# Attention sums with P as the fixed operand, one copy out of PSUM, and log-sum loads moved into the attention phase

## What was changed

P's transpose becomes the fixed operand of the sums and V the moving one, so the bank holds queries on partitions and can be stored as it is. The buffer of the turned output, its four transposes and ScalarE's copy go; VectorE copies the bank to the store rows, after the masks of a step and before its copy of P. ScalarE issues the store one pair earlier than before. Eleven of the twelve loads of maxima and denominators are issued in the phase, each once the stores that it reads have landed; the last is issued where all twelve were.

```diff
-    turn_o_at = {units[4 * i].q + 8: i for i in range(N_TASK)}
...
-        p_o = pb("c_p_o", [P, 4, P])
+        p_o = pb("c_p_o", [P, CH])
...  # SyncE
+                lse_at = {}
+                for g in range(3):
+                    of = [i for i, x in enumerate(tasks) if x.g == g]
+                    for n in range(3 if g == 0 else 4):
+                        last = of[4 * n + 3] if g == 0 else of[-1]
+                        lse_at.setdefault(last_unit(last).q // 2 + 7 + (2 * n if g else 0), []).append((g, 4 * n, last))
...
+                    for g, t, last in lse_at.get(s, ()):
+                        for k in range(2):
+                            sp.wait_ge(og_out[k], 16 * ((last - k) // 2 + 1))
+                        late_lse(g, t)
...  # ScalarE
-                def o_evac(i):
-                    act.wait_ge(pv_done, last_unit(i).u + 1)
...
-                    nc.scalar.copy(oT[:, :, :], p_o[:, :, :]).then_inc(o_evacd, 1)
...
-                    if q in turn_o_at:
-                        ends_copy(turn_o_at[q])
-                    if q - 2 in turn_o_at:
-                        o_store(turn_o_at[q - 2])
+                    if q - 2 in sum_at and sum_at[q - 2][1].c == 3:
+                        ends_copy(sum_at[q - 2][1].i)
+                        o_store(sum_at[q - 2][1].i)
...  # VectorE
-                    V.tensor_copy(og[:, i % 2, 0:CH], p_qk[:, :]).then_inc(o_moved, 1)
+                    V.tensor_copy(og[:, i % 2, 0:CH], p_o[:, :]).then_inc(o_evacd, 1)
...
-                    for x in score_at.get(q, ())[0:1]:
+                    for x in score_at.get(q, ()):
                         mask_and_max(x)
-                    if q in turn_o_at:
-                        o_move(turn_o_at[q])
-                    for x in score_at.get(q, ())[1:2]:
-                        mask_and_max(x)
+                    if q in sum_at and sum_at[q][1].c == 3:
+                        o_evac(sum_at[q][1].i)
...  # TensorE
-                    for b in ((1,) if near else (0, 1)):
-                        n = x.i if b else tasks[x.i].prev
-                        for h in range(2):
-                            cols = slice((2 * x.c + h) * HD, (2 * x.c + h + 1) * HD)
-                            last = nc.tensor.matmul(p_o[HD * h:HD * (h + 1), x.c, :], v[:, n % KEPT, cols],
-                                                    pT[:, x.u % 2, 2 * h + b, :], start=(b == 1 if near else b == 0),
-                                                    stop=(b == 1))
+                    for h in range(2):
+                        cols = slice((2 * x.c + h) * HD, (2 * x.c + h + 1) * HD)
+                        for b in ((1,) if near else (0, 1)):
+                            n = x.i if b else tasks[x.i].prev
+                            last = nc.tensor.matmul(p_o[:, cols], pT[:, x.u % 2, 2 * h + b, :], v[:, n % KEPT, cols],
+                                                    start=(b == 1 if near else b == 0), stop=(b == 1))
...
-                    if q in turn_o_at:
-                        transposes(turn_o_at[q], 2)
...  # loads after the phase
-        def load_lse():
-            for t in range(0, NT, 4):
-                for g in range(3):
-                    sp.dma_start(lse[:, t:t + 4, g, :], OG[:, g, CH:].rearrange("(t p) c -> p t c", p=P)[:, t:t + 4, :]
-                                 ).then_inc(lse_in, 16)
+        def load_lse(g, t):
+            sp.dma_start(lse[:, t:t + 4, g, :], OG[:, g, CH:].rearrange("(t p) c -> p t c", p=P)[:, t:t + 4, :]
+                         ).then_inc(lse_in, 16)
...
-            load_lse()
+            load_lse(0, NT - 4)
```

More of the change, by code:

```diff
@@ L212, in plan_phase @@
         sb("m_weights", [P, (160160 - 147872) // 4])
-        B["og"], B["ends"], B["oT"] = sb("c_og", [P, 2, OG_W]), sb("c_ends", [P, 4, 2 * NH]), sb("c_oT", [P, 4, P])
+        B["og"], B["ends"] = sb("c_og", [P, 2, OG_W]), sb("c_ends", [P, 4, 2 * NH])
     return B
@@ L450, in project @@
     turn_q_at = {units[4 * i].q - 6: i for i in range(N_TASK)}
-    turn_o_at = {units[4 * i].q + 8: i for i in range(N_TASK)}
     turn_kd_at = {at + 2: n for n, at in t_at.items()}
-    turn_at = sorted((q, place, (i, a)) for a, place, of in ((1, 5, turn_k_at), (0, 5, turn_q_at), (2, 1, turn_o_at),
-                                                          (3, 3, turn_kd_at)) for q, i in of.items())
+    turn_at = sorted((q, place, (i, a)) for a, place, of in ((1, 5, turn_k_at), (0, 5, turn_q_at), (2, 3, turn_kd_at)) for q, i in of.items())
     tqk_no = {what: n + 1 for n, (_, _, what) in enumerate(turn_at)}
-    turned_first = {what: [sum(1 for i, a in tqk_no if a == kind and tqk_no[i, a] < n) for kind in range(4)]
+    turned_first = {what: [sum(1 for i, a in tqk_no if a == kind and tqk_no[i, a] < n) for kind in range(3)]
                     for what, n in tqk_no.items()}
@@ L479, in project @@
         key_of = lambda u: early_keys[key_at[u]] if u < units_early else ck[:, key_at[u], :]
-        qk, v, qT, kT, sm, pT, og, ends, oT = [B[k] for k in ("qk", "v", "qT", "kT", "sm", "pT", "og", "ends", "oT")]
+        qk, v, qT, kT, sm, pT, og, ends = [B[k] for k in ("qk", "v", "qT", "kT", "sm", "pT", "og", "ends")]
         sb("m_projection", [P, (186656 - 24992) // 4])
@@ L540, in project @@
         pt_done, pv_done, o_evacd, o_turned = sem("c_pt_done"), sem("c_pv_done"), sem("c_o_evacd"), sem("c_o_turned")
-        pt_evacd, o_moved = [sem("c_pt_evacd_act"), sem("c_pt_evacd_dve")], sem("c_o_moved")
+        pt_evacd = [sem("c_pt_evacd_act"), sem("c_pt_evacd_dve")]
         turns_ = sem("c_turns")
@@ L554, in attention_over @@
             eng.wait_ge(o_turned, N_TASK)
-            eng.wait_ge(o_moved, N_TASK)
+            eng.wait_ge(o_evacd, N_TASK)
             for k in range(2):
@@ L853, in _ @@
                     block_load_at.setdefault(form_over[n % NFORM], []).append(k)
-                SP_END = max(LATE // 2 + 6, *qk_load_at, *v_load_at) + 1
-                late_tail, late_tile, late_main = ending.sync(sp)
+                lse_at = {}
[4 more added lines that the diff above has]
+                        lse_at.setdefault(last_unit(last).q // 2 + 7 + (2 * n if g else 0), []).append((g, 4 * n, last))
+                SP_END = max(LATE // 2 + 6, *qk_load_at, *v_load_at, *lse_at) + 1
+                late_tail, late_tile, late_main, late_lse = ending.sync(sp)
                 sp.dma_start(lnw[:, :], A["ln_w"]).then_inc(const_in, 16)
@@ L1132, in o_store @@
                     act.wait_ge(o_turned, i + 1)
-                    act.wait_ge(o_moved, i + 1)
+                    act.wait_ge(o_evacd, i + 1)
                     act.dma_start(rows_in(tasks[i], OG[:, tasks[i].g, :]), og[:, i % 2, :]).then_inc(og_out[i % 2], 16)
@@ L1165, in kd_evac @@
                 def kd_evac(n):
-                    act.wait_ge(tqk_done, tqk_no[n, 3])
+                    act.wait_ge(tqk_done, tqk_no[n, 2])
                     if n >= 1:
@@ L1193, in attend @@
                 def attend(q):
-                    if q in sum_at and sum_at[q][1].c == 3:
-                        o_evac(sum_at[q][1].i)
                     if q in turn_kd_at:
@@ L1447, in q_evac, with o_evac @@
                     V.tensor_copy(qT[:, i % 2, :, :], p_qk[:, :].rearrange("p (c k) -> p c k", c=4)).then_inc(q_evacd, 1)
-                def o_move(i):
-                    dve.wait_ge(tqk_done, tqk_no[i, 2])
+                def o_evac(i):
+                    dve.wait_ge(pv_done, last_unit(i).u + 1)
+                    if i == 0:
+                        dve.wait_ge(mm_done, NSLOT)
                     if i >= 2:
                         dve.wait_ge(og_out[i % 2], 16 * (i // 2))
-                    V.tensor_copy(og[:, i % 2, 0:CH], p_qk[:, :]).then_inc(o_moved, 1)
+                    V.tensor_copy(og[:, i % 2, 0:CH], p_o[:, :]).then_inc(o_evacd, 1)
                 def mask_and_max(x):
@@ L1715, in transposes @@
                 def transposes(i, a):
-                    for done, n in zip((q_evacd, k_evacd, o_moved, kd_evacd), turned_first[i, a]):
+                    for done, n in zip((q_evacd, k_evacd, kd_evacd), turned_first[i, a]):
                         if n:
@@ L1720, in transposes @@
                         pe.wait_ge(h_dve, N_CONV)
-                    if a == 3:
+                    if a == 2:
                         pe.wait_ge(keyed_g, i + 1)
@@ L1725, in transposes @@
                     else:
[L1726 to L1729, removed]
+                        pe.wait_ge(qk_in[i % 2], 32 * (i // 2) + 32)
                         for c in range(4):
-                            y = oT[:, c, :] if a == 2 else qk[:, i % 4, a, c * P:(c + 1) * P]
-                            last = nc.tensor.transpose(p_qk[:, c * P:(c + 1) * P], y, ident[:, :])
+                            last = nc.tensor.transpose(p_qk[:, c * P:(c + 1) * P], qk[:, i % 4, a, c * P:(c + 1) * P], ident[:, :])
                     last.then_inc(tqk_done, 1)
@@ L1858, in attend @@
```

(6 more changed lines are left out.)

## The program it belongs to

```python
# HEADS_PER_GROUP = 8, HEAD_DIM = 64, SEQ = 2048, BAND_BLOCK = 128, three groups with dilation 1, 4 and 16
s = jnp.einsum('bnqhd,bnkhd->bnhqk', qb, kk).astype(jnp.float32)   # 128 queries against own and previous block
s = jnp.where(mask[None, :, None], s, -jnp.inf)
m = jnp.max(s, axis=-1, keepdims=True)
p = jnp.exp(s - m)
den = jnp.sum(p, axis=-1, keepdims=True)
o = jnp.einsum('bnhqk,bnkhd->bnqhd', p / den, vv.astype(jnp.float32))
lse = (m + jnp.log(den))[..., 0]
...
w = jax.nn.softmax(jnp.stack(lses, axis=0), axis=0)                # over the three groups
comb = jnp.einsum('gbsh,gbshd->bshd', w, o)
```

## Baseline

| | us |
|---|---|
| time, median of 3 runs | 2387.86 (2382.49 to 2400.88) |
| profiled execution, its own time | 2381.88 |
| profiled execution, span | 2380.1 |

### Its profile

One profiled execution on the slowest core, in us unless ns is written; L12 is line 12 of the kernel. 1 busy time (PEld: TensorE's weight loads), 2 busy tenths in 40 slices (PEclk: granted clock), 3 DMA queues, 4 the chain that ended last, 5 costly groups with the idle time before them and its releaser, 6 DMA issues. The chain is left out here.

```text
span 2380.1 us, 36205 instructions
## 1 busy us (share of the span) xinstructions
PE 2281.7 (96%) x12996; PEld 1840.0 (77%) x12996; DVE 1699.8 (71%) x3313; ACT 805.8 (34%) x1705; POOL 299.4 (13%) x487
## 2 busy tenths in 40 slices
PE   7999999979999999999999999889999899999998
PEld 5788878767788888888878887668778636888887
DVE  6756668757685688888868887788888758556663
ACT  5332222112224422121122233776777524122121
POOL 1000012212210012222221210111111000000000
PEclk9999999999999999999999999999999999999999
DMA  8999999999996667878787888766555397434431
GB/s 263 254 278 333 280 276 271 258 248 272 289 276 211 205 190 225 276 253 276 240 264 226 264 293 300 226 228 204 166 192 177 127 319 297 186 117 162 165 146 65
DMA packets 271184, 553.40 MB, mean 233 GB/s; under 512 B 33392, under 2 KB 60480, under 8 KB 268896
## 3 DMA queue, kind: packets, MB, share of 16 engines
q1 hardware_dynamic: 200688, 358.77, 44.2%
q0 software_dynamic: 58000, 166.36, 26.9%
q10 hardware_dynamic: 12320, 25.96, 3.0%
HBM read 442.60 MB, written 191.50 MB: 266 GB/s over the span
## 5 line engine op out<-in xcount | busy, mean ns | idle before, releaser
L1663 PE MATMUL b_acc<-b_whi,a_hi 128*128 128x512 f32 x1792 | 707.0, 395 | 14.9 <-DVE b_wlo L1319 7.3
L1664 PE MATMUL b_acc<-b_wlo,a_hi 128*128 128x512 f32 x1792 | 701.4, 391 | 0.0
L1665 PE MATMUL b_acc<-b_whi,a_lo 128*128 128x512 f32 x1792 | 701.3, 391 | 0.0
L1069 ACT CAST b_whi<-b_w 128x2048 fp32r<-128x2048 f32 (+1 forms) x127 | 228.8, 1802 | 528.3 <-PE b_acc L1665 369.2
L1663 PEld LDWEIGHTS b_acc<-b_whi,a_hi 128*128 128x128 f32 x1792 | 338.9, 189 | 88.8 <-issue 9.4
L1665 PEld LDWEIGHTS b_acc<-b_whi,a_lo 128*128 128x128 f32 x1792 | 338.6, 189 | 71.2
L1664 PEld LDWEIGHTS b_acc<-b_wlo,a_hi 128*128 128x128 f32 x1792 | 339.0, 189 | 69.2
L1319 DVE TENSOR_TENSOR b_wlo<-b_w,b_whi 128x2048 fp32r<-128x2048 f32 (+1 forms) x127 | 273.1, 2151 | 92.2 <-ACT b_whi L1069 92.1
L1113 ACT ACTIVATE c_sm<-c_sm,c_ends 128x256 f32<-128x256 f32 (+1 forms) x384 | 172.5, 454 | 16.6 <-DVE c_ends L1467 16.1
L1467 DVE CUSTOM_DVE_ANT_0 c_sm<-c_p_s,c_mask 128x256 f32<-128x256 f32 (+1 forms) x384 | 120.4, 361 | 36.6 <-PE c_p_s L1752 35.3
L981 POOL DMA_DIRECT2D a_x<-tm x188 | 108.1, 586 | 259.0 <-DVE sT L1433 182.0
(11 more groups left out here) (374 smaller groups left out, 3491.3 us busy)
## 6 DMA issues: line engine op xcount, KB each, us to landing
b_w<-t SPq DMA_DIRECT2D x64, 1024.0 KB, 8.0
t<-in_w_in POOLq DMA_DIRECT2D x48, 1024.0 KB, 11.2
b_w<-in_w_in SPq DMA_DIRECT2D x47, 1024.0 KB, 7.8
a_x<-tm POOLq DMA_DIRECT2D x167, 256.0 KB, 7.1
tm<-b_st SPq DMA_DIRECT2D x128, 256.0 KB, 7.3
b_ck<-in_cache_kv_w POOLq DMA_DIRECT2D x96, 256.0 KB, 4.8
c_qk<-tm SPq DMA_DIRECT2D x96, 256.0 KB, 3.3
t<-t POOLq DMA_DIRECT2D x16, 1024.0 KB, 12.7
```

The costliest lines, as they stand in the source:

```text
L1069: nc.scalar.copy(whi[:, b % HI_RING, part, 0:w], w_raw[:, k, part, 0:w]).then_inc(w_hi, 1)
L1663: nc.tensor.matmul(out, stat_hi, mov_hi, start=first, stop=False)
L1664: nc.tensor.matmul(out, stat_hi, mov_lo, start=False, stop=False)
L1665: return nc.tensor.matmul(out, stat_lo, mov_hi, start=False, stop=last)
```

## Timing with the edit

Change in run time: +0.69%.

| | before | changed |
|---|---|---|
| time, median of 11 runs, us | 2391.5 (2381.27 to 2400.88) | 2405.71 (2400.2 to 2414.33) |
| ratio of the runs to those of before | | 1.0069, 95% interval 1.005 to 1.0089 |
| profiled execution, its own time, us | 2381.88 | 2412.64 |
| profiled execution, span, us | 2380.1 | 2410.9 |

The change costs 0.69%, about 16.5 us by the ratio (the medians differ by 14.2 us). The two profiled executions are 31 us apart because that of before lies 10 us under its median and that of the changed kernel 7 us over its own; so I read durations and distances inside the traces, and take the size of the effect from the ratio.

A forecast was written before the change was run, and what follows sets the result against it. The prediction took TensorE to bound the attention phase from about 1600 us. From 2388 us it added 18 for the phase and took off 9 for the log-sum loads and 3 for the last store: 2394 us, range 2355 to 2418 us.

The forecast's parts named there:

- within 1%: Whole kernel: time within 1% of the kernel before, chance 0.55; faster by over 1% 0.22, slower by over 1% 0.23.
- TensorE was said to bound the phase: Attention phase from about 1600 us: TensorE sets the pace, and the change acts on its stream in both directions.
- The beat was said to be that of the load: Sums with P fixed: 128-column loads fill the array and start about 110 ns apart, so halving the moving side doesn't help.
- The sums were sized at 132 us against 90: Sums on TensorE: 1200 instructions at 110 ns take 132 us against 90, 42 us more.
- the transposes at 33 us less: TensorE in the attention phase: 192 transposes of the turned output go, some 33 us less busy time.
- The 60 us that the prediction named as the most: Sums in the attention phase: the stream without pipeline ends gains up to 60 us by them.
- 42 or 30: Sums on TensorE: 42 us more at 110 ns each, taken as 30 us more because gaps hide part.
- 28 to 33 us: Transposes removed from TensorE's stream: 33 us less as busy rows, only about 28 us without pipeline ends.
- The phase was to be 18 us longer: Attention phase: sums against transposes, net of slack in the early tasks, estimated at 18 us more.
- 9 us behind the phase: SyncE behind the phase: eleven of twelve log-sum loads leave, 12 us of issue, of which TensorE's work lets about 9 through.
- The last store was to come 3 us earlier: End of the attention phase: its last store comes some 3 us earlier, counted as 3 us less time.

## Looking back

### Why the prediction was right in its direction, and which steps missed

The kernel got slower by 0.69% (interval 0.5 to 0.89%), 16.5 us; 6 us slower was forecast, and within 1% was called most likely. The main cause: with P as the fixed operand every load of the sums is 128 columns wide instead of 64, and the loads set the beat. In the changed kernel the loads of the sums start 111 ns apart, against a beat of 56 ns before, and 1200 sums keep TensorE busy for 162 us, against 90 us. With V fixed again, nothing turned back and all else as changed they start 55 ns apart, 90 us in all, and the kernel takes 36 us less, 0.8% under the kernel before. With only half of P fixed, still one head at a time, they start 57 ns apart and the kernel is as fast, at 0.9918 of the time before. With P fixed and the moving side doubled to 128 columns the time stayed, at 1.0062 of that before against 1.0069.

- TensorE was said to bound the phase from about 1600 us. The runs bear it out: with the whole change but for the moved loads, the sums keep step with the kernel before until about 1618 us (the 301st starts 136.7 against 136.6 us after the first), and from there to the last they fall behind by 19 us, while VectorE and ScalarE have no more work than before.
- The beat was said to be that of the load, about 110 ns, read from one group of four instructions with operands of the same widths elsewhere in the trace. It was 111 ns. The Trainium skill, page "TensorE: Matmul & The Clock Gate", section "LDWEIGHTS (loading the stationary operand)", gives a load's time as its columns divided by 1.2, in ns, whatever the number of rows. An estimate by that figure is 53 ns for 64 columns and 107 ns for 128. The traces agree in the beats, with 55 to 57 ns and 111 ns; in the trace a single load lasts longer, 137 and 192 ns.
- The sums were sized at 132 us against 90, and the transposes at 33 us less. Here two measures were mixed: 132 us is the beat times 1200, while 90 and 33 us are busy times, which count the end of the pipeline once for each group. Like with like, the sums' beat went from 55 to 111 ns, 67 us for 1200 of them, and their busy time from 90 to 162 us. The 60 us that the prediction named as the most was nearer than its 42 or 30. The transposes' four loads take 0.42 us a task in the trace of before, 20 us in all, and without them and ScalarE's copy, with V fixed, the phase was 18.7 us shorter (411.4 to 392.7), where the prediction had 28 to 33 us.
- The phase was to be 18 us longer. With everything changed but the log-sum loads it was 19.6 us longer. That this is so close is in part luck: 18 is the difference of neither pair of terms (30 less 33, 60 less 28) but a figure put between them, and the gain by the transposes was sized too high. The cost of the fixed P was 38 us in the phase (392.7 to 431.0 us), between the 30 and the 60. That it is less than the 67 us of beats comes in part from waits: ahead of the phase's own groups TensorE waits 38.7 us with V fixed and 21.0 us with P fixed. The rest of the difference isn't accounted for.
- The log-sum loads moved away were to give 9 us behind the phase. Moved alone they gave 4.8 us. This step missed: SyncE was rid of 12 us of issue, but then waited 18.9 us instead of 5.5 us for TensorE to free the buffers of the cache loads, and the first weight load came only 6 us sooner.
- The last store was to come 3 us earlier. This step missed as well. In the changed kernel the last store is issued 2.7 us after the last sum's start, where before it was 4.1 us, but it takes 6.0 us to land and not 3.9 us, so it has landed 8.7 us behind that sum, where before it was 8.0 us. Why the landing takes longer isn't shown. ScalarE could not issue it sooner: it first serves the cache attention's copies, for which it waited 3.2 us for TensorE. Without the moved loads, the stretch from the last sum to the end was 488.2 us against 487.4 us, no gain.

So of the 10 us between the forecast of 6 us slower and the measured 16.5 us, 8 are the gains behind the phase: 12 us were forecast, and 4.8 us less the 0.8 us of the store's side came. Another 2 us are the phase.

The Trainium skill, page "TensorEngine Tiling (Array Packing)", section "When to Use Tiling", advises for a moving side of at most 64 columns to exchange fixed and moving operand and to put two tiles side by side in the array. That is how the kernel before was laid out, and the case bears it out: against P as the fixed operand it is worth 36 us here, and 21.7 us are left of that (ratio 1.0091, the change without its moved loads) after the 192 transposes that it calls for and ScalarE's copy are paid.

### What to carry to other kernels

Cost a matmul by the larger of two widths, that of the fixed operand's load and that of the moving stream, not by the moving columns alone: in the format of this kernel a load of 128 columns hides 64 or 128 moving columns at the same price. With a long stream it is the other way round; in the trace of before, matmuls of the cache attention with 64 fixed and 512 moving columns, 0.59 us each, start (3.65 - 0.59) / 15 = 204 ns apart, far above the 56 ns of the sums with the same loads:

```profile
1940.86 3.65 PE L2354 MATMUL e_p_o<-e_v_forms,e_pm 128*64 128x512 f32 x16
```

Before turning operands around to save a transpose, count the columns to be loaded; here 1200 sums came to start 56 ns further apart to save 192 transposes, 20 us by their starts. And take both sides of such a count from starts, not one from busy time.

Before moving small loads out of a busy queue, look at what the load behind them waits for: if it waits for a buffer, only part of the issue time comes back.

### What the runs showed of the hardware that I hadn't expected

- How long a single instruction lasts in the trace tells little of its cost, for matmuls and for loads. A sum lasts 273 ns at a beat of 55 ns and 275 ns at a beat of 111 ns. Among the sums the load's duration follows the beat, 137 ns for 64 columns and 192 ns for 128. But other groups of the kernel before break this. The first two lines are means from 1500 to 1890 us, the others its timeline:

```profile
L1752 PEld LDWEIGHTS c_p_s<-c_kT,c_qT 64*128 64x128 f32 x1144 | 71.9, 189 | 23.6 <-issue 23.6
L1763 PEld LDWEIGHTS c_p_t<-ident,c_sm 128*128 128x128 f32 x574 | 63.4, 143 | 21.5 <-issue 12.5 <-ACT c_sm L1113 9.0
...
1713.99 1.00 PEld L1752 LDWEIGHTS c_p_s<-c_kT,c_qT 64*128 64x128 f32 x16 [0.20 <-issue]
...
1715.87 0.90 PEld L1763 LDWEIGHTS c_p_t<-ident,c_sm 128*128 128x128 f32 x8
```

  The loads of P's transposes last as short as one of 64 columns, 143 ns, and start (0.90 - 0.14) / 7 = 109 ns apart. Those of the scores last 189 ns, as the wide loads of the sums, and start (1.00 - 0.19) / 15 = 54 ns apart: they are 128 columns wide but only 64 rows high, and the program alternates two heads on different halves of the rows. So the price of 111 ns for a load of 128 columns is shown for operands that don't share the array in this way.
- The doubling of the moving columns from 64 to 128 behind a load of 128 was free to within the interval (ratios 1.0069 and 1.0062).
- The granted clock fell where TensorE had been waiting: between 1900 and 1925 us of the changed kernel's trace its mean was 0.76, a mixture of 1.2 and 2.4 GHz. After a wait of 2.4 us for VectorE it was about 0.5 from 1906 to 1912 us, the lower level, and 1.00 again from 1914 us. In it 16 sums took 3.22 us and later again 2.00 us; this is from its timeline:

```profile
1904.49 1.16 PE L1745 MATMUL c_p_s<-c_kT,c_qT 64*128 64x128 f32 x16 [2.37 <-DVE c_ends L1466]
1905.58 3.22 PE L1769 MATMUL c_p_o<-c_v,c_pT 128*128 128x64 f32 x16
...
1913.04 2.00 PE L1769 MATMUL c_p_o<-c_v,c_pT 128*128 128x64 f32 x16
```

  Why it fell in some executions and less in others wasn't tried. Over the phase the mean was 0.94 in the changed kernel, 0.95 without its moved loads and 0.98 with 128 columns moving, and the phase took 435.8, 431.0 and 432.6 us: the three kernels stream different columns, but nothing here points to more than a few us for the clock.
